# A short convolution moved from channels-on-partitions to tokens-on-partitions

**Profiler page.** One profiled execution on the slowest core, in us unless ns is written; L12 is line 12 of the kernel. 1 busy time (PEld: TensorE's weight loads), 2 busy tenths in 40 slices (PEclk: granted clock), 3 DMA queues, 4 the chain that ended last, 5 costly groups with the idle time before them and its releaser, 6 DMA issues.

```text
span 2371.1 us, 30248 instructions
## 1 busy us (share of the span) xinstructions
PE 2265.5 (96%) x10384; PEld 1875.9 (79%) x10384; DVE 1734.8 (73%) x1935; ACT 1102.2 (46%) x1392; POOL 227.3 (10%) x400
## 2 busy tenths in 40 slices
PE   3689999999999999999999999999999999999997
PEld 2577888778888888888877888877888888888886
DVE  6888888877777777768878878777666555555566
ACT  2235643365445435435454654435553543543542
POOL 2211111110011101001010011101000000000000
PEclk9789999999999999999999999999999999999998
DMA  9987888977888888888975888886677676665563
GB/s 354 391 284 280 310 320 321 327 250 239 292 288 295 283 287 300 282 280 284 320 247 181 274 270 281 288 278 222 195 240 237 225 231 212 214 205 194 174 229 129
DMA packets 174733, 623.14 MB, mean 263 GB/s; under 512 B 19728, under 2 KB 20496, under 8 KB 174096
## 3 DMA queue, kind: packets, MB, share of 16 engines
q1 hardware_dynamic: 114128, 407.50, 49.8%
q0 software_dynamic: 55296, 201.35, 25.4%
q10 hardware_dynamic: 5184, 12.59, 1.7%
HBM read 619.27 MB, written 2.10 MB: 262 GB/s over the span
## 4 chain that ended last, share of the span: by engine, by line
PE 85%; DVE 8%; issue 2%; DMA 2%; ACT 1%; ACTq 1%; SPq 0%; DVEq 0%; POOLq 0%
PE bank L1290 26%; PE bank L1292 26%; PE bank L1291 26%; DVE mod_acc L785 4%; PE bank L1395 2%; PE bank L1370 1%; DVE w_lo L770 1%; DMA raw<-w_out_dram 1%; PE bank L1304 1%; PE bank L1305 1%; PE bank L1306 1%; ACT w_hi L464 1%; ACTq L522 1%; PE bank L1379 1%; DMA Z<-w_mod_dram 0%
## 5 line engine op out<-in xcount | busy, mean ns | idle before, releaser
L770 DVE TENSOR_TENSOR w_lo<-raw,w_hi 128x1024 fp32r<-128x1024 f32 x764 | 932.8, 1224 | 547.9 <-ACT w_hi L464 546.0
L464 ACT ACTIVATE w_hi<-raw 128x1024 fp32r<-128x1024 f32 x764 | 807.8, 1059 | 1110.4 <-PE bank L1292 970.1
L1290 PE MATMUL bank<-w_hi,u_hi 128*128 128x512 f32 x1744 | 695.3, 399 | 0.3 <-DVE u_lo L828 0.3
L1292 PE MATMUL bank<-w_lo,u_hi 128*128 128x512 f32 x1744 | 682.4, 391 | 0.0
L1291 PE MATMUL bank<-w_hi,u_lo 128*128 128x512 f32 x1744 | 682.0, 391 | 0.0
L1290 PE MATMUL bank<-w_hi,m_hi 128*128 128x512 f32 x1200 | 470.1, 392 | 4.0 <-DVE m_lo L828 2.6
L1291 PE MATMUL bank<-w_hi,m_lo 128*128 128x512 f32 x1200 | 467.7, 390 | 0.0
L1292 PE MATMUL bank<-w_lo,m_hi 128*128 128x512 f32 x1200 | 467.6, 390 | 0.0
L1292 PEld LDWEIGHTS bank<-w_lo,u_hi 128*128 128x128 f32 x1744 | 329.2, 189 | 70.3
L1290 PEld LDWEIGHTS bank<-w_hi,u_hi 128*128 128x128 f32 x1744 | 329.6, 189 | 68.4 <-issue 1.4
L785 DVE SCALAR_TENSOR_TENSOR mod_acc<-mod_raw,cond,mod_acc 128x1024 f32<-128x1024 f32 x300 | 383.7, 1279 | 0.1
(11 more groups left out here) (139 smaller groups left out, 1140.8 us busy)
## 6 DMA issues: line engine op xcount, KB each, us to landing
raw<-w_ff_dram SPq DMA_DIRECT2D x512, 512.0 KB, 4.1
mod_raw<-w_mod_dram POOLq DMA_DIRECT2D x320, 512.0 KB, 5.4
raw<-w_in_dram SPq DMA_DIRECT2D x192, 512.0 KB, 5.2
Z<-w_mod_dram POOLq DMA_DIRECT2D x64, 512.0 KB, 8.8
raw<-w_out_dram SPq DMA_DIRECT2D x64, 512.0 KB, 5.7
gate<-b_rows_dram ACTq DMA_DIRECT2D x4, 1024.0 KB, 4.8
Z<-ln_g_dram ACTq DMA_DIRECT2D x16, 256.0 KB, 6.7
Z<-ln_b_dram ACTq DMA_DIRECT2D x16, 256.0 KB, 8.2
```

What stands on the lines that cost most here:

```text
L464: nc.scalar.activation(weights(w_hi, u_hi, unit, j), raw[:, j % RAW, :], ACT.Copy).then_inc(hi_ready, 1)
L770: nc.vector.tensor_tensor(weights(w_lo, u_lo, unit, j), raw[:, j % RAW, :], weights(w_hi, u_hi, unit, j).bitcast(F32), ALU.subtract).then_ ...
L1290: nc.tensor.matmul(o, hi[:, k, tok], wh, start=(k == 0), stop=False)
L1292: ins = nc.tensor.matmul(o, hi[:, k, tok], wl, start=False, stop=(k == KC - 1))
```

**Starting point.**

- median of 3 runs: 2373.86 us (2372.84 to 2377.6)
- profiled execution: 2372.73 us, span 2371.1 us
- TensorE busy: 2265.5 us, 96%
- VectorE busy: 1734.8 us, 73%
- ScalarE busy: 1102.2 us, 46%
- DMA traffic: 623.14 MB, mean 263 GB/s
- mean granted clock of TensorE: 0.987 of full speed

**Task.**

```python
def _causal_short_conv(h, w):
    s = h.shape[1]
    hp = jnp.pad(h, ((0, 0), (CONV_WIDTH - 1, 0), (0, 0)))
    return sum(w[i] * hp[:, i:i + s] for i in range(CONV_WIDTH))

conv = gate_b * _causal_short_conv(gate_c * h_in, conv_w[l])
mixed = _group_rms_norm(jnp.concatenate([attn, conv], axis=-1), mix_norm_g[l])
x = _layer_norm(DEEPNORM_ALPHA * x + (1.0 + g1) * (mixed @ w_out[l]), ln1_g[l], ln1_b[l])
```

**Patch.** The product C * h stays with tokens on partitions. Two copies of it, shifted by one and by two tokens, are made by DMA transfers within SBUF; three rows of taps for each half are broadcast from DRAM over the partitions; VectorE multiplies and adds over 1024 elements per partition. B is multiplied in straight from PSUM by VectorE. ScalarE takes the sums of squares (eight activations with accumulation), VectorE scales by the reciprocal roots, and only the result is transposed; the gain goes in with the split, as for attention. The first two units of the output projection are interleaved: six groups of the first, six of the second, and then the last two of each in turn, with the weights stored in that order.

```diff
+ROWS_AT = [61, 72]
+SHIFT_AT = [64, 88]
+CONV_AT = [66, 90]
+SUM_AT = [72, 96]
+VAR_AT = [73, 97]
+ROOT_AT = [74, 98]
+Y_AT = [77, 101]
...
+def out_order(i):
+    if i < 12:
+        return i // 6, i % 6
+    return (i - 12) // 2, 6 + i % 2
...
+            def load_taps(layer, g):
+                for tap in range(3):
+                    row = 3 * layer + tap
+                    act.dma_start(taps[:, tap, :], conv_rows[row:row + 1, g * NCOL:(g + 1) * NCOL]
+                                  .to_broadcast([P, NCOL])).then_inc(taps_in, 16)
...
+                        if p == SHIFT_AT[g]:
+                            h_unit = base + 3 * g + 7
+                            act.wait_ge(acc_read[h_unit % 2], h_unit // 2 + 1)
+                            for d in (1, 2):
+                                act.dma_start(back[d][d:P, :, :], A[0:P - d, :, :]).then_inc(shift_in, 16)
+                                act.dma_start(back[d][0:d, 1, :], A[P - d:P, 0, :]).then_inc(shift_in, 16)
+                        if p == SUM_AT[g]:
+                            b_unit = base + 3 * g + 8
+                            act.wait_ge(acc_read[b_unit % 2], b_unit // 2 + 1)
+                            for t in range(T):
+                                for h in range(4):
+                                    ins = nc.scalar.activation(squares[:, 4 * t + h, :], Y[:, t, h * P:(h + 1) * P], ACT.Square,
+                                                               accum_out=ssq[:, 4 * t + h:4 * t + h + 1])
+                            ins.then_inc(sum_ready, 1)
...
+                        if p == CONV_AT[g]:
                             convolve(layer, g)
+                        if p == CONV_AT[g] + 2:
+                            sync(nc.vector.tensor_tensor(A, A, taps[:, 2:3, :].to_broadcast([P, T, NCOL]), ALU.mult))
+                            sync(nc.vector.tensor_tensor(Y, Y, A, ALU.add))
+                        if p == 8 * (3 * g + 8) + 7:
+                            dve.wait_ge(pair_used, 8 * (base + u + 1))
+                            for t in range(T):
+                                ins = nc.vector.tensor_tensor(Y[:, t, :], pacc[u % 2][t][:], Y[:, t, :], ALU.mult)
+                            ins.then_inc(acc_read[u % 2], 1)
...
                 def convolve(layer, g):
-                    for tap in range(3):
-                        for c in range(4):
-                            col = (layer * 3 + tap) * 8 + 4 * g + c
-                            w, src = cw[:, col:col + 1], ZT[:, c, tap:tap + SEQ]
...
+                    n = 2 * layer + g + 1
+                    dve.wait_ge(taps_in, 48 * n)
+                    dve.wait_ge(shift_in, 64 * n)
+                    nc.vector.tensor_tensor(Y, back[2], row(0), ALU.mult)
+                    sync(nc.vector.tensor_tensor(back[1], back[1], row(1), ALU.mult))
+                    sync(nc.vector.tensor_tensor(Y, Y, back[1], ALU.add))
...
+            def out_units(layer, unit, side):
+                for i in range(2 * GROUPS):
+                    u, j = out_order(i)
+                    if j == 0:
+                        pe.wait_ge(acc_read[(unit + u) % 2], (unit + u) // 2)
+                    pe.wait_ge(split_ready, SPLITS * layer + 8 + j + 1)
+                    group(8 * unit + i, i % AHEAD, GK * j, pacc[(unit + u) % 2], m_hi, m_lo)
+                    side(i)
...
-                        if p == SSQ_AT[g]:
-                            pe.wait_ge(sq_ready, 2 * layer + g + 1)
...
-                        if p == R_AT[g]:
-                            pe.wait_ge(rms_ready, 2 * layer + g + 1)
...
+                        if p == Y_AT[g]:
+                            pe.wait_ge(y_ready, 2 * layer + g + 1)
                             for i in range(2):
+                                turn(JOB[("y", layer, g)] + i,
+                                     lambda c, t: Y[:, t, (2 * i + c) * P:(2 * i + c + 1) * P])
```

More of the change, by code:

```diff
@@ L108 @@
     TAKEN |= {MIXER_AT[_layer] + _p
-              for _p in (Q_AT[_layer] + K_AT[_layer] + O_AT[_layer] + Z_AT + B_AT + R_AT
+              for _p in (Q_AT[_layer] + K_AT[_layer] + O_AT[_layer] + Y_AT
                          + [_start + 3 for _g in range(2) for _start in HEAD_AT[_layer][_g]])}
@@ L148 @@
 START_LAST = START_LABELS * START_SLABS - START_LABELS - 1
+def out_order(i):
+    if i < 12:
+        return i // 6, i % 6
+    return (i - 12) // 2, 6 + i % 2
+OUT_DONE = [max(i for i in range(2 * GROUPS) if out_order(i)[0] == u) for u in range(2)]
 def start_order(p):
@@ L179, in transpose_jobs @@
             side += [(HEAD_AT[layer][g][h] + 3, g, 2, "p", 1, 4 * g + h) for h in range(4)]
-            side += [(O_AT[layer][g], g, 3, "o", 2, g), (Z_AT[g], g, 4, "z", 2, g), (B_AT[g], g, 5, "b", 2, g),
-                     (R_AT[g], g, 6, "r", 2, g)]
+            side += [(O_AT[layer][g], g, 3, "o", 2, g), (Y_AT[g], g, 4, "y", 2, g)]
         first, last = MIXER_AT[layer], FF_AT[layer]
@@ L193, in transpose_jobs, with build @@
     return at
-def build(nc, x, cond_c, ln_cols, w_in, w_out, w_ff1, w_ff2, w_mod, b_mod, b_rows, conv_w, mix_g, ln1_g, ln1_b,
+def build(nc, x, cond_c, ln_cols, w_in, w_out, w_ff1, w_ff2, w_mod, b_mod, b_rows, conv_rows, mix_g, ln1_g, ln1_b,
           ln2_g, ln2_b, cos, sin, mask, ident, out):
@@ L236, in build @@
         KT = Z[:, 5120:6144].rearrange("p (h n) -> p h n", h=4)
-        Y = KT
-        ZT = Z[:, 6144:7176].rearrange("p (h n) -> p h n", h=4)
+        Y = Z[:, 5120:6144].rearrange("p (t n) -> p t n", t=T)
+        back = [None, B, V]
+        squares = Z[:, 0:1024].rearrange("p (i n) -> p i n", n=P)
+        taps = Z[:, 6144:7680].rearrange("p (a n) -> p a n", a=3)
         QT = Z[:, 6144:7168].rearrange("p (h n) -> p h n", h=4)
@@ L252, in build @@
         mixg = sb("mixg", [P, DEPTH * KC])
-        cw = sb("cw", [P, DEPTH * 3 * 8])
         cc_in = sb("cc_in", [P, KC])
@@ L307, in build @@
         sd_ready = sem("sd_ready")
-        sq_ready = sem("sq_ready")
-        rms_ready = sem("rms_ready")
+        taps_in = sem("taps_in")
+        shift_in = sem("shift_in")
+        sum_ready = sem("sum_ready")
+        y_ready = sem("y_ready")
         start_ready = sem("start_ready")
@@ L360, in _ @@
             small = [(idn[:], ident), (cs[:], cos), (sn[:], sin), (msk[:], mask), (mod_b[:], b_mod),
-                     (mixg[:], mix_g), (cw[:], conv_w), (cc_in[:], cond_c), (lnc[:], ln_cols)]
+                     (mixg[:], mix_g), (cc_in[:], cond_c), (lnc[:], ln_cols)]
             for dst, src in small:
@@ L629, in side @@
                             if p == start + 5:
-                                act.wait_ge(o_done, 10 * layer + 4 * g + h + 1)
+                                act.wait_ge(o_done, 8 * layer + 4 * g + h + 1)
                                 act.wait_ge(rinv_ready, head + 1)
@@ L655, in side @@
                             ins.then_inc(acc_read[u % 2], 1)
-                        if p == Z_AT[g]:
-                            for i in range(2):
[L658 to L673, removed]
@@ L674, in side @@
-                        if p == SSQ_AT[g]:
-                            deviation(8 * layer + 2 + g)
-                        if p == R_AT[g]:
[L677 to L683, removed]
+                        if p == ROWS_AT[g]:
+                            if g:
+                                b_unit = base + 8
+                                act.wait_ge(acc_read[b_unit % 2], b_unit // 2 + 1)
+                            load_taps(layer, g)
@@ new lines, in side @@
+                        if p == VAR_AT[g]:
+                            deviation(8 * layer + 2 + g)
+                        if p == Y_AT[g]:
+                            for i in range(2):
+                                job = JOB[("y", layer, g)] + i
+                                n = SPLITS * layer + 12 + 2 * g + i
+                                col = KC * layer
+                                split(n, n % 2, job, job % 2, m_hi, 8 + 4 * g + 2 * i,
+                                      lambda c: (mixg[:, col + c:col + c + 1], 0.0))
+                                split_high(job // 2 + 1, n % 2, job % 2, m_hi, 8 + 4 * g + 2 * i)
@@ L742, in mlp @@
                         relu_square(base + w)
-            act.wait_ge(small_in, 16 * 9)
+            act.wait_ge(small_in, 16 * 8)
             act.wait_ge(ones_ready, 3)
@@ L1010, in start_quarter, with residual @@
                 one(3)
-            def residual(unit, par, s, alpha):
-                dve.wait_ge(pair_used, 8 * unit + 8)
+            def residual(unit, par, s, alpha, done):
+                dve.wait_ge(pair_used, done)
                 sl = slice(s * NCOL, (s + 1) * NCOL)
@@ L1074, in side @@
                             ins.then_inc(acc_read[u % 2], 1)
-                            sync(nc.vector.memset(ZT[:, :, 0:2], 0.0))
-                        if p == Z_AT[g] + 1:
+                            if g == 0:
```

(99 more changed lines are left out.)

**After the run.** The kernel now needs 4.0% more time.

The new kernel takes 2468.51 us (median of 4 runs, 2463.01 to 2470.83) where the kernel before took 2373.98 us in the same comparison. The ratio is 1.0395, 95% interval 1.038 to 1.041: about 94.5 us slower.

What follows compares the result with a forecast made beforehand. TensorE was taken to set the pace. Savings of 18.5 us and two 1.30 us waits, about 21 us, less 8 us (2 for VectorE, 6 for copies) gave 13 to 15 us: 2359 us predicted, range 2348 to 2370.

Steps and rivals of the forecast that it cites:

- the landing of the copies: VectorE's wait for the shifted copies: 256 KB broadcasts land after 8.2 us; charged 1.5 us a pass, 6 us.
- The way to the other side: Copies land well later than 8.2 us, TensorE lacks split weights by 6 us a pass, kernel near 2380 us; slower: 0.09.
- TensorE's work that goes away: Transposes, sums of squares and root spreading in four passes: 4.62 us less a pass, 18.5 us in four.
- The two waits of 1.30 us: TensorE idle at 420 and 1550 us, first output unit awaiting last convolution chunks; both should go through interleaving.
- VectorE's work: Six passes over 1,024 elements and the product with B: about 1.3 us more a pass than what they replace.
- The 2 us that it was to cost TensorE in the first layer: Layer 0 near 470 us, VectorE already at 9.77 of 10 us: some TensorE gain lost, say 2 us.
- 21 less 8: Net over the stage: about 21 us of TensorE gains less 8 us of charges, about 13 to 15 us faster.

**Why the prediction was wrong.**

**The main cause.** The copy that is shifted by one token covers 127 partitions and runs on a single DMA engine. It shows as 26 to 27 GB/s at a DMA share of 0.06 to 0.07 (1/16) while no compute engine works, and the copies have landed about 35 us after it was issued in each of the four passes. VectorE waits for them in front of the weight splits. The four groups of split weights that are ready are 48 matmuls, some 10 us of work (an estimate from the 46 matmuls in 10 us that the kernel before showed at 470 us), and then TensorE stands still. Cutting that one copy into 112 and 15 partitions, at the price of one more issue and with nothing else changed, took the kernel from 2468.5 to 2388.5 us: 80.0 of the 94.5 us. Cutting it into 124 and 3 left it at 2420.5 us, with four engines at work (108 GB/s, share 0.27). Issuing it last, so that ScalarE was no longer held in a later issue, left the time at 2471.5 us, with VectorE waiting 106.8 us for the copies and not 56.4. The Trainium skill, page DMA: Bandwidth & Descriptors, section on why a DMA increments its semaphore by 16, says how the count comes about: the largest number up to 16 that divides the outermost size, with 127 partitions on one engine as an example; the shares agree.

**The step that failed: the landing of the copies.** The prediction took 8.2 us as the landing time of the shifted copies, from broadcasts of 256 KB over 128 partitions, and charged 1.5 us a pass for VectorE's wait for them. That row was right for its own kind (9.0 us in the new kernel) but answered for another shape: it ran over all 128 partitions, and the copy has 127. It also had half the bytes of one copy, and a pass makes two (508 and 504 KB). With the copies left out the kernel takes 2362.0 us, so the copies cost 106.5 us, 26.6 us a pass and not 1.5. Even with the copy cut at 112 partitions they cost 26.5 us, 6.6 us a pass: they land 13.62 us after the last issue in the first pass, beside weights, with the DMA engines full (share 1.02 to 1.06). The charge would have been too small in either case. How much of the 6.6 us is VectorE's waiting and how much the weights that the copies delay was not separated.

**The way to the other side** was named: copies later than 8.2 us, TensorE out of split weights. It was priced at 6 us a pass and 2380 us, which is close to what the copy cut at 112 does (2388.5 us); the uncut one did more than four times that. The chance of 0.09 for a slower kernel rested on a landing time of the wrong shape.

**TensorE's work that goes away** (one of two sets of transposes, the matmuls for the sums of squares and those that spread the roots) was forecast at 18.5 us. With the copies left out TensorE's busy time fell by 16.7 us. Right in mechanism, and 1.8 us too large.

**The two waits of 1.30 us** of the first output unit for the last convolution chunks were to go, 2.6 us in all, and with the copies left out they are gone. In their place TensorE waits 4.8 us in two goes for the sums of the first output unit to be taken out of PSUM, as the interleaving lets that unit end only two groups before the third begins, and 3.3 us once for the result that it transposes. The forecast had neither. With the copies left out TensorE's idle time is 2358.4 - 2248.8 = 109.6 us against 105.6 us before, 4.0 us more, where the forecast without its charge for copies had 0.6 us less (2.6 gone, 2 added). This and the 1.8 us of the term before make 6.4 of the 7 us between the 2355 us that this part of the forecast comes to (2374 - 18.5 - 2.6 + 2) and the 2362.0 us measured.

**VectorE's work** was put at 1.3 us more a pass, 5.2 us in all. Its busy time went from 1734.8 to 1738.9 us, 4.1 us more: the size was about right. The 2 us that it was to cost TensorE in the first layer were not measured by themselves.

**The sum.** 21 less 8 is 13, which gives 2361 us; the 2359 us that was predicted took the upper end of the "13 to 15". That is small beside the miss of 109.5 us.

**A term that was missing: the clock.** Behind the long idle stretches of the new kernel TensorE's granted clock was at 0.50, and it stayed there for a while after work returned: seven matmuls in 3 us at 0.50, fourteen in 3 us at 1.00. Between the kernel without copies and the one with them, TensorE's busy time differs by 2272.1 - 2248.8 = 23.3 us for the same instructions, beside 87.4 us of idle time (197.0 less 109.6). Not all of the 23.3 us is a price. With the copy of 127 partitions issued last, TensorE stood still in one stretch of each pass and not in two, it was busy 2257.2 us, only 8.4 us longer than without copies, and the kernel took 2471.5 us all the same. That fits a pass whose end the landing of the copy sets: what runs slowly before it waits for it in any case.

**What to carry to other kernels.**

Before a transfer is priced from a row of the profile, compare the outermost sizes of the two: a copy of 127 partitions is not a slightly smaller copy of 128. When one has to be shifted by a partition, cut it so that the large piece has a multiple of 16 partitions (112 is the one such size tried here), and check the DMA share in a stretch where little else moves: 1/16 or 4/16 tells the number of engines. Compare the bytes too. And a wait that stands on an engine in front of the work that feeds TensorE should be priced as landing time less the work prepared ahead. The clock's fall adds to it where work runs slowly behind the landing.

**What the runs showed of the hardware.**

- One DMA engine moved 26 to 27 GB/s between places in SBUF. With the copy of 127 partitions issued last, its queue was the only one that moved anything from 326 to 336 us: 64 packets, 0.26 MB, a share of 6.4% of sixteen engines.
- Four engines moved 108 GB/s, packets of other queues included (the copy cut into 124 and 3).
- A transfer that crowds one engine held up transfers of other queues too. The queues of the new kernel from 330 to 336 us (packets, MB, share of 16 engines):

```profile
q10 hardware_dynamic: 24, 0.10, 4.0%
q0 software_dynamic: 14, 0.05, 2.0%
q1 hardware_dynamic: 4, 0.01, 0.5%
```

The three shares make 6.5%, one engine of sixteen. The trace's packet records show one packet at a time in 5.85 of these 6 us, with the queues taking turns. The packets of the modulation (q0) and of the weights (q1) are among them while the other fifteen engines move nothing: what is left of these loads waits for its turn on the engine that the copy (q10) uses. Alone at 27 GB/s the 508 KB would take some 20 us, an estimate; they took about 35 us.

- ScalarE was held 12.5 to 13.6 us in the issue of a later transfer behind the copy of 127 partitions on its own queue, in three of the four passes one of only 2 KB. With that copy issued last no issue of the copies took longer than 1.5 us. What holds the issue stays open.
